# Softmax row maxima moved from column to row by TensorE and ScalarE instead of by DMA

## The diff under test

The DMAs of `max_row` are gone. A new `turn_max` on TensorE multiplies a column of maxima by an identity matrix into one row of bank 5, four tiles to a half; a new `row_copy` on ScalarE copies each half (1 by 512) into the query row. The scores use three banks (2 to 4) instead of four, `rough` begins at step 4 instead of sharing step 5, `row_max` moves with it, and the inversion of the sums of the second half moves from step 4 to step 5 on VectorE. A float32r copy of the identity is made once.

```diff
--- before.py
+++ after.py
@@ -157,6 +157,7 @@
         q_turn = reg_work[:, 8384:8384 + S]
         inv_bc = reg_work[:, 9408:9408 + S].rearrange("p (a q) -> p a q", a=2)
         kr_raw = reg_work[:, 9408:9408 + S]
+        ident_r = parts_at("ident_r", "reg_work", 10952, [P, P])
         nm = parts_at("nm", "reg_work", 11080, [P, T])
         sums = reg_work[:, 11088:11096].rearrange("p (a c) -> p a c", a=2)
         inv = reg_work[:, 11096:11104].rearrange("p (a c) -> p a c", a=2)
@@ -341,7 +342,9 @@
         pv_done = sem("pv_done")
         mx_done = sem("mx_done")
         max_done = sem("max_done")
-        row_out = [sem(f"row_out{i}") for i in range(2)]
+        mt_done = sem("mt_done")
+        row_out = sem("row_out")
+        idr_out = sem("idr_out")
         ones_out = sem("ones_out")
         un_out = sem("un_out")
         ld_sum = sem("ld_sum")
@@ -489,15 +492,7 @@
                 sp.wait_ge(inv_stored, h * 32 + (half * 16 + 16))
                 sp.dma_start(inv_bc[0:VH, half, :], inv_rows[half:half + 1, :].broadcast_to([VH, 512])).then_inc(ld_bc, 16)
 
-            def max_row(n, np_, half):
-
-                with nc.allow_non_contiguous_dma(reason="128 maxima from a column to a row"):
-                    for t in range(4 * half, 4 * half + 4):
-                        sp.wait_ge(max_done, n * T + (t + 1))
-                        sp.dma_start(qT_hi[np_][QH:QH + 1, t * P:(t + 1) * P].bitcast(F32).rearrange("o (p c) -> o p c", c=1),
-                                     nm[:, t:t + 1].bitcast(F32)).then_inc(row_out[half], 16)
-
-            def head(h, first, odd_next, wq_left, wk_left, pair, nxt=True):
+            def head(h, first, odd_next, wq_left, wk_left, pair):
                 if wq_left:
                     sp.wait_ge(wq_rest, h + 2)
                     load_wq(h * QH + 2 * QH)
@@ -506,14 +501,8 @@
                     load_wk(pair + 1)
                 if not first:
                     spread(h - 1, 1)
-                if nxt:
-                    max_row(h + 1, 1 if odd_next else 0, 0)
                 spread(h, 0)
-                if nxt:
-                    max_row(h + 1, 1 if odd_next else 0, 1)
-
-            max_row(0, 0, 0)
-            max_row(0, 0, 1)
+
             head(0, True, True, True, True, 0)
             with sp.Fori(0, 6) as hh:
                 for q in range(2):
@@ -525,7 +514,7 @@
             sp.dma_start(Ga, ln_g[0, 0:1, :].broadcast_to([P, D])).then_inc(ld_ln, 16)
             sp.dma_start(Ba, ln_b[0, 0:1, :].broadcast_to([P, D])).then_inc(ld_ln, 16)
             head(H - 2, False, True, False, False, 7)
-            head(H - 1, False, False, False, False, 7, False)
+            head(H - 1, False, False, False, False, 7)
 
             for t in range(T):
                 if t == 0:
@@ -722,24 +711,35 @@
                         ins = mm(PS[:, bank, hi - lo - P:hi - lo], ident_bf[:], causal_bf[:], False, True)
                 ins.then_inc(mx_done, 1)
 
+            def turn_max(n, i):
+
+                pe.wait_ge(max_done, n * T + (i + 1))
+                if i == 0 and not (isinstance(n, int) and n == 0):
+                    pe.wait_ge(row_out, n * 2)
+                if i == 4:
+                    pe.wait_ge(row_out, n * 2 + 1)
+                ins = mm(PS[0:1, 5, (i % 4) * P:(i % 4 + 1) * P], nm[:, i:i + 1], ident_r[:], True, True)
+                if i % 4 == 3:
+                    ins.then_inc(mt_done, 1)
+
             def scores(h, hp, c):
 
                 half, j, q0, w, diag = chunk(c)
-                if not (isinstance(h, int) and h == 0 and c < 4):
-                    pe.wait_ge(exp_done, h * CHUNKS + (c - 3))
+                if not (isinstance(h, int) and h == 0 and c < 3):
+                    pe.wait_ge(exp_done, h * CHUNKS + (c - 2))
                 if c == 0:
                     pe.wait_ge(k_out, h * 2 + 2)
                     pe.wait_ge(lo_out, h * 2 + 2)
                 if c in (0, 4):
                     pe.wait_ge(q_rest, h * 2 + (1 + half))
-                    pe.wait_ge(row_out[half], h * 64 + 64)
-                at = PS[:, 2 + c % 4, 0:w]
+                    pe.wait_ge(row_out, h * 2 + (1 + half))
+                at = PS[:, 2 + c % 3, 0:w]
                 ks, qs = slice(j * P, (j + 1) * P), slice(q0, q0 + w)
                 mm(at, kT_hi[hp][0:QH + 1, ks], qT_hi[hp][0:QH + 1, qs], True, False)
                 mm(at, kT_hi[hp][0:QH, ks], qT_lo[hp][0:QH, qs], False, False)
                 ins = mm(at, kT_lo[hp][0:QH, ks], qT_hi[hp][0:QH, qs], False, not diag)
                 if diag:
-                    ins = mm(PS[:, 2 + c % 4, 0:P], causal_bf[:], ident_bf[:], False, True)
+                    ins = mm(PS[:, 2 + c % 3, 0:P], causal_bf[:], ident_bf[:], False, True)
                 ins.then_inc(s_done, 1)
 
             def values(h, hp, c):
@@ -768,6 +768,8 @@
                 n, np_ = h + 1, 1 - hp
                 for c in range(CHUNKS):
                     scores(h, hp, c)
+                    if c == 0:
+                        turn_max(h, T - 1)
                     if nxt and c < 2:
                         if c == 0:
                             pe.wait_ge(max_done, n * T)
@@ -778,9 +780,9 @@
                         if c == 2:
                             pe.wait_ge(wk_rest, pair + 1)
                         k_proj(c - 2, c - 2)
-                    if nxt and c == 5:
-                        rough(n, np_, 0, pair)
-                    if nxt and c >= 5:
+                    if nxt and c >= 4:
+                        if c >= 5:
+                            turn_max(n, c - 5)
                         rough(n, np_, c - 4, pair)
                     if not nxt and 2 <= c < 10:
                         mod_row(c - 2)
@@ -815,7 +817,12 @@
             for g in range(16):
                 v_proj(g)
                 if g in (4, 5, 7, 8, 10, 11, 13, 14):
-                    if i == 0:
+                    if i >= 1:
+                        if i == 1:
+                            pe.wait_ge(idr_out, 1)
+                            pe.wait_ge(q_turned, 2)
+                        turn_max(0, i - 1)
+                    else:
                         pe.wait_ge(krT_out, 2)
                     rough(0, 0, i, 0)
                     i += 1
@@ -1037,6 +1044,10 @@
                     act.wait_ge(k_kept, h + 2)
                 nc.scalar.activation(kT_hi[1][0:NOPE, cols], k_keep[0:NOPE, cols], ACT.Copy).then_inc(k_out, 1)
 
+            def row_copy(h, hp, half):
+                act.wait_ge(mt_done, h * 2 + (half + 1))
+                nc.scalar.activation(qT_hi[hp][QH:QH + 1, half * 512:(half + 1) * 512], PS[0:1, 5, :], ACT.Copy).then_inc(row_out, 1)
+
             def v_head(n, np_):
                 nc.scalar.activation(v_h[np_][:, :, 0:VH], V_all[:, :, bass.ds(n, 1), :].rearrange("p t o d -> p t (o d)"),
                                      ACT.Copy).then_inc(vh_out, 1)
@@ -1054,12 +1065,14 @@
                 act.wait_ge(s_done, h * CHUNKS + (c + 1))
                 if not (isinstance(h, int) and h == 0 and c < 4):
                     act.wait_ge(pv_done, h * CHUNKS + (c - 3))
-                nc.scalar.activation(probs[c % 4][:, 0:w], PS[:, 2 + c % 4, 0:w], ACT.Exp).then_inc(exp_done, 1)
+                nc.scalar.activation(probs[c % 4][:, 0:w], PS[:, 2 + c % 3, 0:w], ACT.Exp).then_inc(exp_done, 1)
 
             def head(h, hp, first, nxt, pair, wq_left, wk_left, pair_next):
                 n, np_ = h + 1, 1 - hp
                 for c in range(CHUNKS):
                     probabilities(h, c)
+                    if c == 1:
+                        row_copy(h, hp, 1)
                     if nxt:
                         if c in (2, 3):
                             if np_ == 1:
@@ -1079,6 +1092,8 @@
                             nc.scalar.activation(wq_hi[:], wq_raw, ACT.Copy).then_inc(wq_split, 1)
                         if c == 8 and np_ == 1 and wk_left:
                             split_wk(pair_next)
+                        if c == 9:
+                            row_copy(n, np_, 0)
                     else:
                         if c == 0:
                             act.wait_ge(ld_wo, 16)
@@ -1121,6 +1136,8 @@
                 act.wait_ge(v_done, g + 1)
                 nc.scalar.activation(V_all[:, g // 2, 0:8, :].rearrange("p h d -> p (h d)"), PS[:, v_bank(g), :],
                                      ACT.Copy).then_inc(vA_out, 1)
+                if g == 10:
+                    row_copy(0, 0, 0)
             act.wait_ge(vA_out, 8)
             act.wait_ge(vD_out, 8)
             v_head(0, 0)
@@ -1309,6 +1326,7 @@
             latent_rest(T - 1)
 
             then(dve_.memset(q_turn[0:NOPE, :], SCALE))
+            dve_.tensor_copy(ident_r[:], ident[:]).then_inc(idr_out, 1)
             for i in range(2):
                 ins = dve_.tensor_copy(kT_hi[i][QH:QH + 1, :].rearrange("o (t q) -> o t q", t=T),
```

(6 more changed lines are left out.)

## What the kernel has to compute

```python
scale = (QK_NOPE + QK_ROPE) ** -0.5            # 64 + 32 per head
s = einsum('bqhd,bkhd->bhqk', qn, k_nope) + einsum('bqhr,bkr->bhqk', qr, k_rope)
s = s.astype(float32) * scale
s = where(key_pos[None, :] <= q_pos[:, None], s, -inf)
p = softmax(s, axis=-1)
return einsum('bhqk,bkhd->bqhd', p, v)         # v_head 64
...
x = layer_norm(ALPHA * x + (1 + g1) * (o @ w_o))
x = layer_norm(ALPHA * x + (1 + g2) * experts(modulated x))
```

## Baseline

| | |
|---|---|
| time, median of 3 runs | 1179.95 us (1179.87 to 1181.88) |
| profiled execution, its own time | 1181.88 us |
| its span in the trace | 1180.1 us, mean granted clock 0.946 |
| busy, whole span | PE 88%, DVE 62%, ACT 38%, POOL 29% |
| attention heads, about 170 to 585 us | PE busy 96% in 300 to 350 us, clock 1.00 |
| same stretch, ACT / DVE / POOL busy | 20.9 / 25.2 / 14.5 us of 50 |
| stores of maxima (L497) | 128, median 2.5 us to landing |

### Its profile

One profiled execution on the slowest core, in us unless ns is written; L12 is line 12 of the kernel. 1 busy time (PEld: TensorE's weight loads), 2 busy tenths in 40 slices (PEclk: granted clock), 3 DMA queues, 4 the chain that ended last, 5 costly groups with the idle time before them and its releaser, 6 DMA issues.

```text
span 1180.1 us, 15437 instructions
## 1 busy us (share of the span) xinstructions
PE 1040.5 (88%) x4558; PEld 723.0 (61%) x4559; DVE 734.2 (62%) x978; ACT 445.0 (38%) x709; POOL 340.4 (29%) x307
## 2 busy tenths in 40 slices
PE   0999799999999999994889984799999999999971
PEld 0755576566666666662468874677777777777630
DVE  8288544545455454552559887467777777777548
ACT  0433424443344443341512100355555555555402
POOL 1000304222233232321314331233333333333327
PEclk9999899999999999997989995699999999999986
DMA  9976000111111111114122235378999895698573
GB/s 348 345 254 198 7 12 13 23 19 21 21 27 21 16 25 16 27 15 183 14 74 75 72 125 232 134 286 309 357 343 352 317 343 188 247 343 316 188 293 147
DMA packets 100453, 187.12 MB, mean 159 GB/s; under 512 B 70210, under 2 KB 70210, under 8 KB 85058
## 3 DMA queue, kind: packets, MB, share of 16 engines
q1 hardware_dynamic: 89764, 169.90, 41.6%
q0 software_dynamic: 10656, 16.80, 4.1%
HBM read 181.21 MB, written 27.33 MB: 177 GB/s over the span
## 4 chain that ended last, share of the span: by engine, by line
PE 80%; DVE 12%; DMA 3%; issue 2%; ACT 2%; POOL 0%; DVEq 0%; SPq 0%; ACTq 0%; POOLq 0%
PE banks L606 75%; PE banks L918 3%; DVE kT_lo L1330 2%; DVE reg_mod L1249 2%; DMA reg_work<-reg_work 1%; DMA reg_work<-inv_rows 1%; PE banks L935 1%; DVE reg_h L1349 1%; PE banks L616 1%; PE banks L860 1%; DMA reg_mod<-in_b_mod_dram 1%; DVE reg_x L1669 0%; DVE reg_up L1664 0%; DVE bn L1665 0%; PE banks L648 0%
## 5 line engine op out<-in xcount | busy, mean ns | idle before, releaser
L1610 DVE TENSOR_TENSOR wgu_lo<-gu_ring,wgu_hi 128x2048 fp32r<-128x2048 f32 x72 | 164.6, 2287 | 97.3 <-ACT wgu_hi L1188 95.5
L1188 ACT ACTIVATE wgu_hi<-gu_ring 128x2048 fp32r x72 | 137.7, 1914 | 159.1 <-PE banks L606 134.7
L1057 ACT ACTIVATE reg_work<-banks 128x512 f32<-128x512 f32 x192 | 93.3, 489 | 243.8 <-PE banks L606 243.6
L606 PE MATMUL banks<-reg_work 128*65 128x512 f32 (+1 forms) x448 | 170.4, 479 | 7.5 <-DVE reg_work L1575 7.5
L1338 DVE TENSOR_REDUCE nm<-banks 128x1 fp32r<-128x128 f32 (+7 forms) x128 | 96.6, 755 | 94.7 <-PE banks L606 94.5
L606 PE MATMUL banks<-reg_x,reg_work 128*128 x288 | 129.7, 593 | 1.7 <-DVE reg_work L1621 1.7
L606 PE MATMUL banks<-qT_hi,kT_hi 97*128 97x512 f32 x192 | 121.9, 635 | 1.7 <-DVE reg_x L1416 1.7
L606 PE MATMUL banks<-wgu_hi,xgT_hi 128*128 128x512 f32 x288 | 117.8, 409 | 4.4 <-DVE xgT_lo L1600 4.4
L606 PE MATMUL banks<-wgu_hi,xgT_lo 128*128 128x512 f32 x288 | 114.6, 398 | 0.0
L606 PE MATMUL banks<-wgu_lo,xgT_hi 128*128 128x512 f32 x288 | 113.8, 395 | 0.0
L606 PE MATMUL banks<-kT_hi,qT_hi 96*128 96x512 f32 (+1 forms) x192 | 61.5, 375 | 28.7 <-DVE nm L1338 14.8
(11 more groups left out here) (301 smaller groups left out, 1997.0 us busy)
## 6 DMA issues: line engine op xcount, KB each, us to landing
gu_ring<-in_w_gate_dram SPq DMA_DIRECT2D x32, 1024.0 KB, 6.5
gu_ring<-in_w_up_dram SPq DMA_DIRECT2D x32, 1024.0 KB, 9.4
reg_x<-in_w_down_dram SPq DMA_DIRECT2D x32, 1024.0 KB, 10.0
reg_up<-in_w_mod_dram SPq DMA_DIRECT2D x16, 1024.0 KB, 7.1
reg_x<-in_x_dram SPq DMA_DIRECT2D x2, 2048.0 KB, 14.2
reg_klo<-in_w_mod_dram SPq DMA_DIRECT2D x4, 1024.0 KB, 5.6
reg_work<-in_w_mod_dram SPq DMA_DIRECT2D x4, 1024.0 KB, 5.1
reg_work<-inv_rows SPq DMA_DIRECT2D x32, 128.0 KB, 3.8
```

Source lines behind the costliest of these rows:

```text
L606: return nc.tensor.matmul(o, a, b, start=start, stop=stop, skip_group_check=True)
L1057: nc.scalar.activation(probs[c % 4][:, 0:w], PS[:, 2 + c % 4, 0:w], ACT.Exp).then_inc(exp_done, 1)
L1188: nc.scalar.activation(wgu_hi[half][:], raw[:, :, half * 4:half * 4 + 4, :], ACT.Copy).then_inc(gu_hi, 1)
L1610: dve_.tensor_tensor(wgu_lo[half][:], raw[:, :, half * 4:half * 4 + 4, :], wgu_hi[half][:].bitcast(F32), ALU.subtract).then_inc(gu_lo, 1)
```

## Timing with the edit

Run time went up by 2.8%.

The changed kernel took 1213.8 us (median of four, 1212.06 to 1215.57) against 1179.91 us before (1178.96 to 1181.88): a ratio of 1.0285, 95% interval 1.0265 to 1.0305. It is 33.9 us slower. The profiled execution took 1210.85 us, with a span of 1209.1 us at a mean granted clock of 0.951 (before 0.946), so the clock is not the cause. The first matmul of the experts starts 33.06 us later after the change (786.54 against 753.48 us), so the loss is all ahead of it.

The account below looks back on a forecast made before the run. TensorE was taken to set the time in the attention. Turns 14, bank wait 20, first turn 4, less 2 at the stall, made 36 us on 1180; predicted 1215 us, range 1201 to 1226.

Parts of the forecast that it names:

- TensorE sets the time of the heads: In the attention, TensorE's matmuls follow each other without a gap; each of the sixteen heads takes about 24 us.
- the stores of maxima gave nothing when they went: In the ordinary heads TensorE waits for none of the 128 small stores on the DMA queue; removing them gives nothing.
- The wait at the shared bank: Fifth turn, behind the tenth chunk's scores, waits for ScalarE's exponential and half-row copy: 1.3 us in 15 heads, 20 us.
- The 128 turns: Added TensorE matmuls turning a column of maxima into a row, eight a head: 0.12 us each, 13 to 15 us.
- The first turn behind the keys' remainder: First turn also needs the first maximum, which VectorE takes after the keys' remainder: 0.3 us in 15 heads, 4 us.
- One chunk of work moved ahead of the long stall: Second-last head: the inversion comes after two maxima, so TensorE gets one chunk further before it stalls: 2 us back.
- Three score banks cost nothing: Scores in the attention: three banks instead of four cost nothing, as TensorE already needs the exponential three chunks back.
- The way to the other side: The 14.8 us stall is a stuck maxima store and vanishes, ScalarE's copy is hidden, turns cost half: 1172 us; faster 0.06.

## Looking back

### Why the prediction was right

The main cause is a wait that the change put into TensorE's own order. Both halves of a row of maxima go through one PSUM bank, and the first turn into the second half stands right behind the scores of the tenth chunk. It has to wait until ScalarE has taken the exponential of those same scores (0.49 us) and copied the first half out (0.58 us). TensorE was idle for 1.28 us there in each of 15 heads, 19.2 us, and the step grew by 1.51 us, from 1.94 to 3.45. With this one turn moved a step later, and nothing else changed, the kernel took 1190.42 us, 1.0093 times the kernel before on the same chip, in place of 1.0285 times. That is two thirds of the loss (0.0192 of 0.0285; each ratio is to the kernel before, measured beside it).

Step by step:

- **TensorE sets the time of the heads, and the stores of maxima gave nothing when they went.** Right. With the DMAs put back and the turns and copies left out, the heads took the same 50.20 us a pair as before the change (50.22). That is 25.1 us a head; the prediction said about 24, which none of its terms uses.
- **The wait at the shared bank, put at 1.3 us a head and 20 us in all.** Right in place and mechanism, and a little low in size: with the turn moved a pair of heads fell from 54.76 to 51.85 us, 1.45 us a head or 21.8 us. In the trace after the change the scores' last matmul starts at 408.78 us; where nothing is waited for the next one starts 0.04 us later, and here it started at 410.29, so 1.47 us late. The prediction's own count gives 1.35, as it has 0.05 us of gaps around the copy, where the trace has 0.02 ahead of it and 0.15 behind it. The idle time of 1.28 us is smaller because it runs from the modelled end of a matmul, behind which the next would have started earlier.
- **The 128 turns, put at 0.12 us each, 14 us.** Too high (and 128 times 0.12 is 15.4). With the first and the fifth turn of each head moved a step later, the kernel took 1187.2 us against 1176.53 with the rows by DMA; in the heads that is 0.074 us a turn with its copies, 9.5 us (10.7 by the times). Issuing every turn's matmul twice cost 0.03 to 0.05 us for each one added. The 0.12 us was read off matmuls of 128 columns whose weights also had 128 columns, and their loads take 0.19 us. A turn's weights are one column, loaded in 0.08 us. That the load makes the difference was not tried by itself, and it cannot be all. The turns do not cost the same everywhere: in the changed kernel the steps with the second, third and eighth turn grew by 0.11 to 0.14 us, as the prediction had it, those with the fourth and sixth by 0.05 to 0.06, and that with the seventh hardly at all. Why is open. The Trainium skill, "TensorE: Matmul & The Clock Gate", section "Back-to-back issue gap", gives about 81 ns for a matmul of 128 columns with its weight load in a stream. The 0.074 us of a turn is near it; the 0.12 us between the matmuls with full weights is half as much again, and there the measurement decides.
- **The first turn behind the keys' remainder, 0.3 us in 15 heads, 4 us.** Right: moving it a step later, on top of the fifth, gave 0.23 us a head, 3.5 us by the trace, and 3.2 us by the times (with intervals that overlap). The sum of short waits hides it, being 13.9 us before and after the change: with the DMAs put back and the rest of the change kept it was 12.0 us, so the earlier rough tile had taken off 1.9 us and the first turn put as much on. In the length of the two steps around the first turn it is seen directly.
- **One chunk of work moved ahead of the long stall, 2 us back.** Right in sign, too high in size: with the whole change the second-last head grew by 1.4 us (41.20 to 42.56), the others by 2.3 us on average, so 0.9 us came back. With the DMAs put back that head was 1.3 us shorter than before the change, but the transfer of sums that it waits for was itself 0.9 us shorter there (13.32 against 14.24), so that figure is no measure of the order alone.
- **Three score banks cost nothing.** Right: with three banks and the rows by DMA the ratio to before was 0.9983 (0.9968 to 0.9998).

The measured terms give 9.5 + 21.8 + 3.5 - 0.9 = 33.9 us, the same as by the times; that it meets to a tenth is chance, as executions of one kernel differ by some 3 us. The forecast of 36 us was this close partly because one term was 4.5 us too high and another 2 us too low. The way to the other side did not happen: the transfer that causes the long stall is that of the sums, and it takes 14.20 us after the change, without stores of maxima, and 14.24 before, with them.

That TensorE has to wait at the bank at all, when it writes columns that ScalarE is not reading, was not tried without the wait, and neither was a bank for each half. The Trainium skill, "PSUM — Partial Sum Buffer", section "PSUM bank collisions raise a hardware error", states that a write by TensorE and a read by ScalarE of one bank and quadrant at once is an error; no run here shows it.

### What to carry to other kernels

When an engine that sets the time is given a wait for another engine, ask what that other engine does first: here its copy stood behind an exponential of the scores that had just been made, so the wait could not be short, and one step more of distance removed it. Replacing DMAs that nobody waits for by work on the busiest engine loses that work even if it is placed well: the best placement tried was still 0.63% slower than the kernel before, with its DMAs. Measure such a change by the length of each step between two like instructions, as a table of waits can stay the same while the step grows.

### What the runs showed of the hardware

- The weight load of one float32 column takes 0.08 us, that of 128 columns 0.19 us (min, median and max in ns), after the change:

```profile
L595 PEld LDWEIGHTS banks<-ident_r,nm x128: 79/82/145, 151.2 to 596.6; 128*1 128x1 f32 x128
L595 PEld LDWEIGHTS banks<-qT_lo,kT_hi x192: 189/192/332, 170.9 to 618.5; 96*128 96x128 f32 x192
```

The Trainium skill, "TensorE: Matmul & The Clock Gate", section "LDWEIGHTS (loading the stationary operand)", has a load's time in proportion to its columns, which by estimate would be 0.8 ns for one column and 107 for 128. The trace has medians of 82 and 192 ns, and the measurement decides.

- A copy by ScalarE from PSUM of one partition by 512 takes as long (0.58 us) as one of 65 partitions by 512: in these two rows the number of partitions makes no difference.
- An idle stretch of TensorE recorded as 1.28 us lengthened a step by 1.51 us, of which 0.06 us is the turn that waited (its start to the next matmul's, 410.29 to 410.35). The recorded idle time, which runs from the modelled end of a matmul, is less here than what was lost.
- None of these pauses lowered the granted clock in the trace after the change (1.00 from 200 to 550 us). The stall of 13.8 us did. From 569 to 582 us, with TensorE idle, it was 0.58, and from 582 to 587 us, with TensorE at work again, 0.50, which is 1.2 GHz:

```profile
582.00:587.00 5.00, 4.32 (x11) 2.25 (x12) 1.31 (x3) 0.23 (x1) 0.00 (x0) 0.50 0.14 27
```

- With the fifth turn moved a step later the clock fell once without such a stall, to 0.54 from 439 to 441 us, where TensorE was busy throughout; the pauses just before it, 0.77 and 0.41 us, are those of every second head in that trace. No run shows why.
